# Attention of two layers as a pipeline over its steps: undivided maps, one minimum and one exponential per map, scores ahead of older values

### What does this kernel compute?

```python
def diff_attention(q, k, v, lam, g_subln, lam_init):
...
        s = jnp.einsum('bqhmd,bkhmd->bmhqk', qblk, k, preferred_element_type=jnp.float32) * scale
        p = jax.nn.softmax(s, axis=-1)
        a = p[:, 0] - lam * p[:, 1]
        return jnp.einsum('bhqk,bkhv->bqhv', a.astype(v.dtype), v)
...
    o = rms_norm(o, g_subln) * (1.0 - lam_init)
```

### Which lines change?

- **Maps stay undivided.** Map 0 is no longer divided by its sum. With s0 and s1 the two sums, DVE forms p0 - lambda * (s0 / s1) * p1, which is s0 times the old difference. The inverse root of the sub-norm takes the factor s0 out again, once EPS is multiplied by s0 squared: two DVE instructions of 128x20 per layer (`sfar`), with all sums kept in `ssum`.
- **The scale is put into q.** ACT writes q with the factor -1/8, and DVE takes a minimum per map (128x640 each) instead of one maximum over both and a product. ACT's exponential takes the minimum as bias and -1 as scale.
- **Each map is handed on by itself.** There is a semaphore pair per map, so map 0's exponential can start while map 1's minimum runs, and the exponential itself releases the bank.
- **The order is a pipeline over steps.** PE: scores of s, turn of the unit before, values of s - 2, the unit, transposes of s - 1. DVE: both minima of s, column, difference of s - 1, output of s - 2, row. ACT: both exponentials of s, then the copy of the turned difference of s - 1. The scores go half by half, map 0 and map 1 in turn.
- **Releases without a detour.** Where an instruction was followed by a wait for itself and a release, it now releases its bank itself (`free`).

The diff, cut to its core:

```diff
@@ PE
+                def scores(s):
+                    h, t = steps[s]
+                    pe.wait_ge(rope_ready, 2 * H * l + 2 * h + 2)
+                    for j in range(2 if t < 4 else 1):
+                        lo, w = (j * HALF, HALF) if t < 4 else (T, T_CTX)
+                        for m in range(2):
+                            if j == 0:
+                                fill(("score", l, s, m), 2 * m)
+                            last = mm(bank(2 * m + j, 0, w), qT[64 * m:64 * m + 64, h, t * 128:(t + 1) * 128],
+                                      kT[64 * m:64 * m + 64, h, lo:lo + w], start=True, stop=True)
+                            if j == 1 or t == 4:
+                                last.then_inc(bank_full[2 * m], 1)
...
+                for s in range(len(steps)):
+                    scores(s)
+                    if turn is not None:
+                        ada_turn(turn)
+                        turn = None
+                    if s >= 2:
+                        values(s - 2)
+                    count = ADA_STEPS[l][s % NT]
+                    if count:
+                        ada(n)
+                        turn = n
+                        n += 1
                     if s:
                         turn_probs(s - 1)
...
+                values(len(steps) - 2)
                 turn_probs(len(steps) - 1)
                 values(len(steps) - 1)
@@ ACT
-                            nc.scalar.copy(qT[:, c, :].rearrange("p (a n) -> p a n", a=2), pair(2 * (c % 4))).then_inc(q_out, 1)
+                            nc.scalar.activation(qT[:, c, :].rearrange("p (a n) -> p a n", a=2), pair(2 * (c % 4)), ACT.Copy,
+                                                 scale=-SCALE).then_inc(q_out, 1)
...
                 def turned(s):
                     full(act, ("aT", l, s))
+                    if s >= 2:
+                        full(act, ("o", l, s - 2))
                     w = T if s % NT < 4 else 128
-                    nc.scalar.copy(aT[:, s % 2, 0:w], bank(4, 0, w)).then_inc(aT_ready, 1)
-                    act.wait_ge(aT_ready, 20 * l + s + 1)
-                    act.nop().then_inc(bank_free[4], 1)
+                    free(nc.scalar.copy(aT[:, s % 2, 0:w], bank(4, 0, w)), ("aT", l, s))
...
-                        nc.scalar.activation(dst, src, ACT.Exp, bias=nmx[:, m:m + 1], scale=SCALE,
-                                             accum_out=ssum[:, m:m + 1]).then_inc(exp_ready, 1)
-                    act.wait_ge(exp_ready, 40 * l + 2 * s + 2)
-                    act.nop().then_inc(bank_free[0], 1)
+                        free(nc.scalar.activation(dst, src, ACT.Exp, bias=smn[:, m:m + 1], scale=-1.0,
+                                                  accum_out=ssum[:, m, t, h:h + 1]), ("score", l, s, m))
+                    if s:
+                        turned(s - 1)
@@ DVE
+                def difference(s):
+                    h, t = divmod(s, NT)
+                    w = T if t < 4 else T_CTX
+                    for m in range(2):
+                        b, count, _ = fills.named["score", l, s, m]
+                        dve.wait_ge(bank_free[b], count)
+                    link(v.reciprocal(rsum[:, :], ssum[:, 1, t, h:h + 1]))
+                    link(v.tensor_scalar(coef[:, :], ssum[:, 0, t, h:h + 1], rsum[:, 0:1], nlam[:, l:l + 1], ALU.mult, ALU.mult))
+                    p0, p1 = probs[:, s % 2, 0, 0:w], probs[:, s % 2, 1, 0:w]
+                    v.scalar_tensor_tensor(out=p0, in0=p1, scalar=coef[:, 0:1], in1=p0, op0=ALU.mult, op1=ALU.add).then_inc(a_ready, 1)
...
+                    lowest(s, 0)
+                    lowest(s, 1)
+                    if col:
+                        ada_col(*col)
+                        col = None
+                    if s:
+                        difference(s - 1)
+                    if s >= 2:
+                        drain_o(s - 2)
...
+                link(v.tensor_reduce(ssq[:, c:c + 20], o_sq[:, :, :].rearrange("p t (h e) -> p (t h) e", h=H), AX.X, ALU.add))
+                s0 = ssum[:, 0, :, :].rearrange("p t h -> p (t h)")
+                link(v.scalar_tensor_tensor(out=sfar[:, :], in0=s0, scalar=EPS * V, in1=s0, op0=ALU.mult, op1=ALU.mult))
+                v.tensor_tensor(ssq[:, c:c + 20], ssq[:, c:c + 20], sfar[:, :], ALU.add).then_inc(ssq_ready, 1)
```

122 lines of the change are left out of this document (45 added, 77 removed).

### What does the profiler show before the change?

The page is one execution under the profiler, slowest core; times in us unless marked ns, Lnnn a source line. Parts: engine busy times, 40 slices in busy tenths (PEclk is TensorE's granted clock), DMA queues, the critical chain, the costliest instruction groups (busy, mean ns, idle before and its releaser), DMA issues.

```text
span 1961.9 us, 26578 instructions
## 1 busy us (share of the span) xinstructions
PE 1664.1 (85%) x10595; PEld 1471.1 (75%) x10596; DVE 805.2 (41%) x1114; ACT 643.3 (33%) x777; POOL 425.8 (22%) x218
## 2 busy tenths in 40 slices
PE   5999788969999999997899777976486998796992
PEld 2997556859999999996897556856476987796892
DVE  1205655432222222225204656444365444553753
ACT  3410323243211112123510333243265444543632
POOL 2320002443342223234330002420211010011003
PEclk9999988989999999999899898986688999898996
DMA  7311554213122111211221432202387665775754
GB/s 320 116 67 50 176 195 149 86 41 143 64 84 87 64 64 64 86 64 65 81 74 36 140 129 106 86 1 83 125 266 261 200 203 175 249 237 170 264 169 129
DMA packets 42576, 253.55 MB, mean 129 GB/s; under 512 B 5056, under 2 KB 7232, under 8 KB 16224
## 3 DMA queue, kind: packets, MB, share of 16 engines
q1 hardware_dynamic: 35200, 226.67, 32.8%
q0 software_dynamic: 6544, 22.61, 4.5%
q10 hardware_dynamic: 720, 2.62, 0.3%
HBM read 232.48 MB, written 19.46 MB: 128 GB/s over the span
## 4 chain that ended last, share of the span: by engine, by line
PE 69%; DVE 11%; ACT 8%; DMA 5%; issue 5%; POOL 2%; SPq 0%; DVEq 0%; ACTq 0%; POOLq 0%
PE ps L369 25%; PE ps L755 11%; PE ps L661 7%; PE ps L768 6%; PE ps L628 5%; PE ps L477 3%; ACT probs L1195 3%; DMA raw<-stream 3%; PE ps L573 2%; DVE smx L1435 2%; DVE wl L1660 2%; ACT wh L1272 1%; DVE probs L1445 1%; ACT z L1099 1%; PE ps L559 1%
## 5 line engine op out<-in xcount | busy, mean ns | idle before, releaser
L963 POOL TENSOR_TENSOR wl<-raw,wh 128x2048 fp32r<-128x2048 f32 x61 | 286.4, 4704 | 806.6 <-ACT wh L1089 806.5
L755 PE MATMUL ps<-wh,xg 128*128 128x256 f32 x1536 | 299.3, 293 | 56.9 <-issue 51.9
L755 PEld LDWEIGHTS ps<-wh,xg 128*128 128x128 f32 x1536 | 253.4, 200 | 61.4 <-issue 60.5
L1660 DVE TENSOR_TENSOR wl<-raw,wh 128x2048 fp32r<-128x2048 f32 x96 | 219.7, 2292 | 182.5 <-ACT wh L1272 178.8
L369 PE MATMUL ps<-hn_h,wh 128*128 128x320 f32 x1088 | 253.4, 314 | 14.3 <-ACTq L1254 8.4
L369 PE MATMUL ps<-hn_l,wh 128*128 128x320 f32 x1088 | 250.2, 311 | 0.0
L369 PE MATMUL ps<-hn_h,wl 128*128 128x320 f32 x1088 | 249.7, 311 | 0.0
L1272 ACT CAST wh<-raw 128x2048 fp32r<-128x2048 f32 x96 | 183.0, 1909 | 127.8 <-PE ps L768 57.3
L755 PE MATMUL ps<-wl,xg 128*128 128x256 f32 x768 | 223.0, 290 | 0.0
L369 PEld LDWEIGHTS ps<-hn_h,wh 128*128 128x128 f32 x1088 | 183.4, 190 | 19.1 <-ACTq L1254 11.0
L369 PEld LDWEIGHTS ps<-hn_l,wh 128*128 128x128 f32 x1088 | 184.1, 190 | 0.0
(11 more groups left out here) (241 smaller groups left out, 2749.3 us busy)
## 6 DMA issues: line engine op xcount, KB each, us to landing
raw<-stream SPq DMA_DIRECT2D x205, 1024.0 KB, 4.9
sum_d<-zero POOLq DMA_DIRECT2D x7, 512.0 KB, 5.8
x<-x SPq DMA_DIRECT2D x5, 512.0 KB, 8.6
hn_d<-hrow ACTq DMA_DIRECT2D x5, 512.0 KB, 2.6
eacc<-sum_d SPq DMA_DIRECT2D x5, 512.0 KB, 5.4
y<-x SPq DMA_DIRECT2D x5, 512.0 KB, 2.6
hn_d<-zero POOLq DMA_DIRECT2D x2, 512.0 KB, 12.0
consts<-consts SPq DMA_DIRECT2D x1, 968.5 KB, 4.5
```

Of the source, the lines that this page charges most:

```text
L755: last = mm(bank(b, st * COLS, (st + 1) * COLS), xg[h][:, k, part, st * 128:(st + 1) * 128], w[:, k * COLS:(k + 1) * COLS], start=(k == 0 ...
L963: nc.gpsimd.tensor_tensor(wl[s][:, :], raw[s][:, :], wh[s][:, :].bitcast(F32), ALU.subtract).then_inc(wl_ready, 1)
L1660: v.tensor_tensor(wl[s][:, :], raw[s][:, :], wh[s][:, :].bitcast(F32), ALU.subtract).then_inc(wl_ready, 1)
```

### How long did it take before?

| what | us |
|---|---|
| median of three runs | 1962.5 |
| the profiled execution: its time | 1963.7 |
| the profiled execution: its span | 1961.9 |
| attention of layer 0, 182.87 to 321.87 | 139.0 |
| attention of layer 1, 1073.56 to 1204.69 | 131.1 |
| PE busy over the span | 1664.1 |
| DVE busy over the span | 805.2 |
| ACT busy over the span | 643.3 |

### What was predicted before the run?

A step was taken as bound by one ring through DVE and ACT. Attentions of 107.5 and 99.0 us plus 1.5 per layer for the clock make 209.5 for 270.1, 60.6 less: 1902 us, range 1885 to 1935.

### What happened to the run time?

The edit saved 3.1% of the run time.

The changed kernel takes **1900.6 us** (median of four runs, 1899.1 to 1902.5) where the kernel before took 1962.05 beside it (four runs, 1959.4 to 1963.6): a ratio of 0.969, 95% interval 0.967 to 0.971. The prediction was 1902.0, in a range of 1885 to 1935.

What follows compares the result with a forecast made beforehand.

Steps and rivals of the forecast that it cites:

- latent step: The repeating step of both attentions, laid out from T, the start of its scores: 4.95 us forecast, 6.57 before.
- POOL's waits, all: Ends of both attentions: DVE differences held by POOL's weight roundings, +4.0 and +2.0 in layer 1, +2.1 in layer 0.
- tails: From the start of an attention's last step to its end: 14.0 us in layer 0, 9.95 in layer 1.
- The ring through DVE: Latent step: scores, minima, column, reciprocal, factor, difference, transposes, next scores; difference ends at T + 4.13, next scores at T + 4.95.
- PE's sum: Latent step, PE's blocks start to start: scores 1.28, turn 0.46, values 1.29, unit 1.00, transposes 0.80; sum 4.83 us.
- The 18 us of the bound: Upper bound for POOL's waits in the attentions, 4 x 4.5 us; the lower was 0, and 8.1 was taken.
- proportional sharing: Alternative for DVE beside POOL at SBUF: they share instead of excluding each other, making the waits some 4 us lower.
- The rival that it would fall as often as now: Both attentions: PE's clock held at 1.2 GHz as often as before; 1931 us, chance 0.15.
- Steps don't overlap: Latent steps: an overlooked in-order wait keeps the ring in one step, saving only 0.65 us each; 1941 us, chance 0.08.
- Maps at once: Scores: the two maps run beside each other, the last pair ends some 0.5 us earlier; 1895 us, chance 0.10.
- At nothing: Sub-norm's two added DVE instructions and ACT's scaled copy of q: taken as costing nothing, 1.6 us if uncovered.
- The column: Latent step: PE's unit might wait for a column behind both minima, T + 2.8 for T + 3.03, 0.2 of slack.

Runs made afterwards that it cites:

- onemin: The changed kernel with one minimum over both maps, handed to ACT at once, instead of one per map: 1903.8 us, ratio 0.971.
- colmid: The changed kernel with POOL's cosine and sine rounding held until the attention's last output is drained, and DVE's column drained between the two minima: 1893.9 us.
- owncol: The changed kernel with POOL's rounding held back, DVE's difference in its own step, transposes mostly ahead of the unit, column matmuls behind the values: 1873.1 us.
- arith: The kernel before with the new arithmetic alone (undivided maps, scale in q, a minimum handed over per map), old order and releases: 1905.6 us.
- arith_one: The kernel before with the new arithmetic in the old order, but one minimum over both maps, handed over once: 1929.9 us, ratio 0.985.
- mapwise: The changed kernel with the scores back in the old order, all of map 0 and then map 1: 1897.6 us, ratio 0.968.
- order: The changed kernel with the old division of map 0 put back and no sums in the sub-norm; new order and minimum per map stay: 1927.1 us.

### Why was the prediction right, step by step?

| step of the prediction | forecast | measured |
|---|---|---|
| first minimum starts | T + 1.12 | T + 1.38 |
| minima end | T + 2.69 | T + 2.94 |
| difference ends | T + 4.13 | T + 4.30 |
| latent step | 4.95 | 5.05 |
| PE's own sum, in this order | 4.83 | 4.73 |
| tile 0, layers 0 and 1 | 4.3, 3.8 | 4.41, 4.02 |
| tile 4, layers 0 and 1 | 5.9, 3.6 | 5.81, 3.29 |
| steps 0 and 1 together | 8.4 | 8.46, 9.67 |
| POOL's waits, all | 8.1 | 8.9 |
| tails | 14.0, 9.95 | 13.7, 10.1 |
| clock | 1.5 per layer | about 0, about 2.4 at steps 1 and 2 |
| attention, layers 0 and 1 | 109.0, 100.5 | 108.4, 102.6 |

**The ring through DVE** sets the step, as forecast: the transposes wait for the difference, everything else is behind it. Its start was mis-sized. The step said that map 0 is complete after the third of four pairs of matmuls, at T + 1.12. But a pair is one matmul of each map, not half a map, so map 0 is complete with the fourth pair: its last record ends at T + 1.342, that of map 1 at T + 1.349, and the first minimum starts at T + 1.38. (The joint minimum of onemin starts at T + 1.52 though its matmuls end no later; DVE waits for two semaphores there.) Both minima took 1.56, as the forecast's end had it (2.69 less 1.12 is 1.57, though two of its 0.82 would be 1.64), so the end is late by the same 0.25; the difference came 1.36 behind it, not 1.44.

**PE's sum** was 0.10 too high. Start to start the blocks are 1.28, 0.47, 1.29 (colmid, where the unit doesn't wait for the column: 198.40 to 199.69), 1.00 and 0.69; I had taken 0.80 for the transposes. With the 0.12 of the column's wait and the 0.2 ahead of the transposes this makes the 5.05. PE's sum set nothing here. What the working did not see is that a better order had 0.5 us a step left: the latent step that repeats in owncol has no wait, and its blocks sum to 4.53.

**POOL.** The three places that the prediction named are the three that the trace shows: 3.6 + 2.6 in layer 1 (forecast 4.0 + 2.0), 3.1 in layer 0 (2.1), by the durations of the difference. Keeping POOL out gave back 8.9 us. The 18 us of the bound were far off; proportional sharing (4 us less) too.

**The clock.** The rival that it would fall as often as now did not come about: 0.98 and 0.93. Its premise, that much of the low clock was hidden before, holds. Two latent steps in a row of the kernel before took 6.75 and 6.39 us, together 13.14, twice 6.57, though the first has a mean clock of 0.75. Where the low clock was longest it did cost: the context step from 240.32 took 10.01 us at 0.66, the two others of layer 0 8.40 at 0.80.

```profile
220.61:227.36 6.75, 6.28 (x44) 3.98 (x44) 4.41 (x11) 2.35 (x5) 0.00 (x0) 0.75 0.39 136
227.36:233.75 6.39, 4.95 (x44) 3.40 (x44) 4.12 (x9) 2.35 (x5) 0.00 (x0) 1.00 0.62 224
240.32:250.33 10.01, 8.68 (x60) 5.69 (x60) 4.85 (x16) 1.50 (x5) 0.00 (x0) 0.66 0.42 158
```

After, those that are left do cost: layer 1 has one at its steps 1 and 2, which took 6.43 and 6.22 us where layer 0 has 5.22 and 5.05.

```profile
1049.76 1.93 PE L382 MATMUL ps<-raw,cond 128*32 128x256 f32 x16 [0.55 <-DVE modc L1379]
```

**Steps don't overlap** (1941) is refuted as a time and instructive as a step. arith has no new order and runs at 1905.6. The price left out the handover for each map, which I had counted only as 0.15 of cost for a second minimum; it is worth 0.75 us a step in the old order (arith_one against arith) and 0.08 in the new one. So the time was right for the kernel as it stands, but the pipeline over steps, without which the prediction saw 1941 us, was not what brought it: all but 1.1 us of the gain in the attentions come without it.

**Maps at once** (1895): the two maps do run beside each other, but in mapwise, which has the order of before, as well as after, and the scores take 1.35 us in all three. So there was nothing left to gain. The reading of the earlier trace rows as pairs within one map was wrong: a map that runs alone has its records 0.27 us apart (mapwise, at 185.91), and the kernel before has its eight in 1.35 us, which leaves no time for one map after the other. The Trainium skill (TensorE: Matmul & The Clock Gate, "Part 3: Packing small matmuls — row/col tiling") says that matmuls on different row groups run at once; mapwise agrees, with the last records of the two maps 0.01 us apart.

**At nothing.** The copy of q takes 705 ns, against 696 in the earlier trace rows; nothing before the first attention or between the two grew by more than 0.2 us. The sub-norm's product ends 9.0 us before PE wants it (320.57 against 329.62), about as it did in the earlier trace rows:

```profile
313.47 7.10 DVE L1509 TENSOR_TENSOR o_norm<-o_all,rstd 128x2560 f32<-128x2560 f32 x1 [4.03 <-POOL rstd L978]
...
329.62 0.63 PE L605 MATMUL ps<-consts,o_norm 128*128 128x128 f32 x4
```

**The column**, which I had named as what could go wrong, did make the unit wait, by 0.12 us (colmid), hidden ahead of the transposes.

**Two errors cancelled**, by luck. The attentions gained 1.5 us less than forecast (59.1 for 60.6), and the stretch behind them gave 4.6 us that no part of the change explains. Without those 4.6 the profiled span would be 1903.0, where the forecast's was 1901.3.

### What carries over to other kernels?

Two edits that shorten the same wait are not worth their sum: price each with and without the other, and look in the timeline for the operation that both of them hide (here DVE's wait for the exponentials). Before ordering an engine's work by hand, put down its blocks start to start where they stand back to back, and compare that sum with the ring; where the ring is longer, the operation to move is the one inside it that has slack elsewhere. A DVE instruction on a ring should not meet a long POOL instruction: holding POOL back by a few microseconds cost nothing here and gave 8.9 us.

### What did the runs show of the hardware?

- More matmuls can be free: 384 more in the attention of layer 0 of the kernel before left its latent steps at 6.57 us and the stretch at 139.5 for 139.0, and the granted clock rose from 0.86 to 0.98, which paid for what they cost in the context steps. A clock below 1.00 in a stretch is no proof of lost time (13.14 us for two steps, with 0.75 in the first), and no proof of the contrary (10.01 for 8.40).
- DVE's factor (128x1, a tensor_scalar) beside POOL's rounding takes its usual 0.27 us at 1129.61 and 1140.20 while the difference right behind it is held for microseconds. In the earlier trace rows a 128x2 product of before did take 2.00 us beside POOL, and in order the division, with one tensor as input, took 4.17 (128x640) and 3.50 (128x128), where the 128x1 factor ahead of it kept its 0.21. So it is not only two-input instructions that are held; of the tensor_scalars seen, the ones with a single column were not. No run tests the width by itself.

```profile
1140.20 0.27 DVE L1451 TENSOR_SCALAR coef<-ssum,rsum,nlam 128x1 f32<-128x1 f32 x1
```

- Matmuls on rows 0 to 63 and on rows 64 to 127 run side by side even where one map is issued whole ahead of the other: in mapwise the last records of the two maps start at T + 0.91 and T + 0.93 and end at T + 1.34 and T + 1.36. Alone, a map took 1.31 us for its four records, so the second map is nearly free and the first is not there any sooner.
